# Rotary scores of latent attention: both roundings of the query stacked in one tile

**Profile.** How to read it: one execution, slowest core, us unless ns; L and a number is a source line. 1 busy time by engine, 2 the same in 40 slices (tenths; PEclk the granted TensorE clock), 3 DMA queues, 4 the chain that set the end, 5 groups by cost and what they waited for, 6 DMA issues and landing times.

```text
span 2122.1 us, 26402 instructions
## 1 busy us (share of the span) xinstructions
PE 2075.6 (98%) x9402; PEld 1716.3 (81%) x9402; DVE 1505.7 (71%) x1831; ACT 862.1 (41%) x1188; POOL 75.4 (4%) x85
## 2 busy tenths in 40 slices
PE   7999999999999989999999999999999999999998
PEld 6887888887788878888888888888788888888886
DVE  5876898788977777445544555435889889888866
ACT  4454322588833364223322333233333333333322
POOL 0000000011100000000000000012000000000000
PEclk9999999999999999999999999999999999999999
DMA  9986869600186746655666556666666457456442
GB/s 314 320 297 215 273 208 254 193 30 9 43 303 215 256 147 208 238 189 183 218 234 196 184 196 224 226 229 209 256 238 249 141 218 264 144 211 238 178 178 80
DMA packets 214353, 435.21 MB, mean 205 GB/s; under 512 B 30180, under 2 KB 69768, under 8 KB 205448
## 3 DMA queue, kind: packets, MB, share of 16 engines
q1 hardware_dynamic: 196136, 361.43, 50.9%
q0 software_dynamic: 16704, 67.11, 8.9%
q10 hardware_dynamic: 1440, 5.70, 0.7%
HBM read 367.09 MB, written 67.11 MB: 205 GB/s over the span
## 4 chain that ended last, share of the span: by engine, by line
PE 86%; DVE 7%; ACT 3%; DMA 2%; issue 2%; SPq 0%; DVEq 0%; ACTq 0%; POOLq 0%
PE bank L2144 11%; PE bank L2142 11%; PE bank L2143 11%; PE bank L2577 7%; PE bank L2579 7%; PE bank L2578 7%; PE bank L2129 6%; PE bank L2130 6%; PE bank L2131 6%; PE bank L2201 1%; PE bank L2203 1%; PE bank L2202 1%; PE bank L2627 1%; PE bank L2626 1%; PE bank L2628 1%
## 5 line engine op out<-in xcount | busy, mean ns | idle before, releaser
L1263 DVE TENSOR_TENSOR lo<-raw,hi 128x1024 fp32r<-128x1024 f32 (+2 forms) x234 | 276.5, 1185 | 375.7 <-ACT hi L723 373.7
L723 ACT ACTIVATE hi<-raw 128x1024 fp32r<-128x1024 f32 (+2 forms) x236 | 239.5, 1023 | 652.2 <-PE bank L2144 408.7
L2142 PE MATMUL bank<-h_hi,hi 128*128 128x512 f32 x1016 | 396.0, 390 | 0.0
L2144 PE MATMUL bank<-h_hi,lo 128*128 128x512 f32 x1016 | 395.3, 389 | 0.0
L2143 PE MATMUL bank<-h_lo,hi 128*128 128x512 f32 x1016 | 395.2, 389 | 0.0
L2577 PE MATMUL bank<-hi,y_use 128*128 128x512 f32 x784 | 307.1, 392 | 7.7 <-DVE acc L2025 3.8
L2579 PE MATMUL bank<-hi,y_use 128*128 128x512 f32 x784 | 305.6, 390 | 0.0
L2578 PE MATMUL bank<-lo,y_use 128*128 128x512 f32 x784 | 305.6, 390 | 0.0
L1206 ACT ACTIVATE hi<-w 128x1024 fp32r<-128x1024 f32 x168 | 178.3, 1062 | 295.9 <-PE bank L2579 217.5
L1949 DVE TENSOR_TENSOR lo<-w,hi 128x1024 fp32r<-128x1024 f32 x168 | 204.3, 1221 | 38.6 <-ACT hi L1206 37.7
L2142 PEld LDWEIGHTS bank<-h_hi,hi 128*128 128x128 f32 x1016 | 190.8, 188 | 40.0 <-issue 0.7
(11 more groups left out here) (321 smaller groups left out, 3105.9 us busy)
## 6 DMA issues: line engine op xcount, KB each, us to landing
raw<-in_w_ada SPq DMA_DIRECT2D x192, 512.0 KB, 5.0
raw<-in_w_mlp_in SPq DMA_DIRECT2D x128, 512.0 KB, 4.3
w<-in_w_mlp_out SPq DMA_DIRECT2D x128, 512.0 KB, 5.3
y_dram<-y_out POOLq DMA_DIRECT2D x32, 1792.0 KB, 8.4
y_use<-y_dram SPq DMA_DIRECT2D x53, 1024.0 KB, 8.9
raw<-in_w_in SPq DMA_DIRECT2D x32, 512.0 KB, 5.2
raw<-in_w_out SPq DMA_DIRECT2D x32, 512.0 KB, 4.8
raw<-in_w_in SPq DMA_DIRECT2D x48, 256.0 KB, 5.4
```

The costliest lines, as they stand in the source:

```text
L723: ins = nc.scalar.activation(dst, src, ACT.Copy)
L1263: ins = tt(dst, src, high.bitcast(F32), ALU.subtract)
L2142: mm(acc[n][:], wh, act_hi[:, k, :], start=first and q == 0, stop=False)
L2144: ins = mm(acc[n][:], wl, act_hi[:, k, :], start=False, stop=last and q == QROWS - 1)
```

**Timings so far.**

| what | value |
|---|---|
| time, median of 3 runs | 2124.38 us (2122.34 to 2126.33) |
| the profiled execution: its span | 2122.1 us |
| TensorE busy | 2075.6 us, 98% of the span, 9402 matmuls |
| VectorE busy | 1505.7 us, 71% |
| ScalarE busy | 862.1 us, 41% |
| granted TensorE clock | full in every slice of the span |
| the three rotary products, each | 32 matmuls, from about 492 to 571 us |

**Task.**

```python
def mla_blocked(q_nope, q_pe, k_nope, k_pe, v):
    # q_nope, k_nope, v (B,8,512,128), q_pe (B,8,512,64), k_pe (B,512,64) shared by all heads
    scale = 1.0 / math.sqrt(QK_B)
    def block(i):                       # 128 queries
        ...
        s = (jnp.einsum("bhqd,bhsd->bhqs", qn, k_nope)
             + jnp.einsum("bhqr,bsr->bhqs", qp, k_pe)).astype(jnp.float32) * scale
        p = jax.nn.softmax(s, axis=-1).astype(v.dtype)
        return jnp.einsum("bhqs,bhsd->bhqd", p, v)
    ...

def reference(...):
    mod = silu(c) @ w_ada + b_ada                      # six shifts, scales, gates
    proj = (rms_norm(x) * (1 + sc_a) + sh_a) @ w_in    # q_a, k_a, v_a, q_b, ckv, k_pe
    ...
    o_a = gqa_blocked(q_a, k_a, v_a)                   # 8 heads, 2 key heads, rotary
    q_nope, q_pe = q_b[..., :128], apply_rope_2d(q_b[..., 128:], cos_b, sin_b)
    kv = (rms_norm(ckv) @ w_kv_b).reshape(B, S, HB, 256)
    k_pe = apply_rope_2d(k_pe, cos_b, sin_b)
    o_b = mla_blocked(q_nope, q_pe, kv[..., :128], k_pe, kv[..., 128:])
    x = x + gt_a * rms_norm(concat(rms_norm(o_a), rms_norm(o_b)) @ w_out)
    h = rms_norm(x) * (1 + sc_m) + sh_m
    return x + gt_m * rms_norm(square(relu(h @ w_mlp_in)) @ w_mlp_out)
```

**Change tried.** The rounded and the remaining part of a head's 64 rotary rows now stand in the two halves of one 128-row tile (`qr_stack`), the high part in the rows where `q_rot` holds that head and the low part in the other half. `kr_hi` holds the rounded key in both halves, with no zeros; `kr_lo` is as before. A query tile takes two products with the same stationary tile: stack by `kr_hi` (high by high and low by high in one), and stack by `kr_lo` (its zeros meet the low part). The split of a pair becomes two ScalarE and two VectorE instructions of 64 partitions, in place of one each of 128 partitions. `kr_hi` takes one ScalarE instruction in place of two, and two memsets of GpSimd go.

```diff
--- before.py
+++ after.py
@@ -252,8 +252,8 @@
         k_nope = sb("k_nope", 68, [HEADS, T])
         v_lat = sb("v_lat", 84, [NT, HEADS, P])
         stage = {"v": (sb("v_hi", 108, [T], F32R), sb("v_lo", 110, [T], F32R)), "k": (kg_hi, kg_lo)}
-        for name, at in (("q", 100), ("qr", 178)):
-            stage[name] = (sb(f"{name}_hi", at, [2, T], F32R), sb(f"{name}_lo", at + 4, [2, T], F32R))
+        stage["q"] = (sb("q_hi", 100, [2, T], F32R), sb("q_lo", 104, [2, T], F32R))
+        qr_stack = sb("qr_stack", 178, [2, 2, T], F32R)
         o_hi, o_lo = sb("o_hi", 52, [KD, T], F32R), sb("o_lo", 84, [KD, T], F32R)
         h2_hi, h2_lo = sb("h2_hi", 52, [KD, T], F32R), sb("h2_lo", 84, [KD, T], F32R)
 
@@ -265,7 +265,7 @@
         q_rot = sb("q_rot", 168, [HEADS // 2, T])
         k_gqa = sb("k_gqa", 164, [2, T])
         v_gqa = sb("v_gqa", 168, [NT, 2, P])
-        kr_hi, kr_lo = sb("kr_hi", 156, [2, T], F32R), sb("kr_lo", 160, [2, T], F32R)
+        kr_hi, kr_lo = sb("kr_hi", 156, [T], F32R), sb("kr_lo", 160, [2, T], F32R)
         ckv = sb("ckv", 172, [KR, T])
         sq = sb("sq", 152, [T])
         sq_sum = sb("sq_sum", 148, [2, T])
@@ -414,6 +414,10 @@
 
             return {1: 0, 2: UNITS_D, 3: UNITS_D + 4}[b] + j
 
+        flat_rows = lambda x: x.rearrange("p a n -> p (a n)")
+        half_rows = (slice(0, ROPE_B), slice(ROPE_B, P))
+        qr_hi_at = lambda pair, m: qr_stack[half_rows[m], pair % 2, m, :]
+        qr_lo_at = lambda pair, m: qr_stack[half_rows[1 - m], pair % 2, m, :]
         block = ctx.enter_context(nc.Block())
 
         O_ORDER = [*range(KD // 2, KD), *range(KD // 2)]
@@ -897,8 +901,7 @@
                             nc.scalar.activation(tok[:, t, :], sets[0][t][:], ACT.Copy, scale=rstd[:, t, 0:1]).then_inc(copied, 1)
                     if j == 7 and b == 1:
                         act.wait_ge(kr_sum, 1)
-                        nc.scalar.activation(kr_hi[0:64, 0, :], tmp[0][0:64, :], ACT.Copy)
-                        nc.scalar.activation(kr_hi[64:128, 1, :], tmp[0][64:128, :], ACT.Copy).then_inc(kr_hi_done, 1)
+                        nc.scalar.activation(kr_hi[:], tmp[0][:], ACT.Copy).then_inc(kr_hi_done, 1)
             flat = lambda x: x.rearrange("p a n -> p (a n)")
 
             def stage_q(grp, h, H):
@@ -912,7 +915,8 @@
             def stage_k(h, pair=None):
 
                 if pair is not None:
-                    nc.scalar.activation(flat(stage["qr"][0][:, bass.ds(pair & 1, 1), :]), flat(q_rot[:, bass.ds(pair, 1), :]), ACT.Copy)
+                    for m in range(2):
+                        nc.scalar.activation(qr_hi_at(pair, m), q_rot[half_rows[m], pair, :], ACT.Copy)
                 nc.scalar.activation(flat(stage["k"][0][:, bass.ds(h & 1, 1), :]), flat(k_nope[:, bass.ds(h, 1), :]), ACT.Copy).then_inc(k_hi_done, 1)
 
             def values_hi(dst, g):
@@ -1522,8 +1526,8 @@
                             tt(tmp[0][:], tmp[0][:], tmp[1][:], ALU.add).then_inc(kr_sum, 1)
                         if j == 7:
                             dve.wait_ge(kr_hi_done, 1)
-                            tt(kr_lo[0:64, 0, :], tmp[0][0:64, :], kr_hi[0:64, 0, :].bitcast(F32), ALU.subtract)
-                            tt(kr_lo[64:128, 1, :], tmp[0][64:128, :], kr_hi[64:128, 1, :].bitcast(F32), ALU.subtract).then_inc(kr_ready, 1)
+                            tt(kr_lo[0:64, 0, :], tmp[0][0:64, :], kr_hi[0:64, :].bitcast(F32), ALU.subtract)
+                            tt(kr_lo[64:128, 1, :], tmp[0][64:128, :], kr_hi[64:128, :].bitcast(F32), ALU.subtract).then_inc(kr_ready, 1)
                             dve.wait_ge(kr_ready, 1)
                             fold(g_q)
                     elif heads:
@@ -1565,8 +1569,8 @@
 
                 dve.wait_ge(k_hi_done, h + 1)
                 if pair is not None:
-                    which = bass.ds(pair & 1, 1)
-                    tt(flat(stage["qr"][1][:, which, :]), flat(q_rot[:, bass.ds(pair, 1), :]), flat(stage["qr"][0][:, which, :]).bitcast(F32), ALU.subtract)
+                    for m in range(2):
+                        tt(qr_lo_at(pair, m), q_rot[half_rows[m], pair, :], qr_hi_at(pair, m).bitcast(F32), ALU.subtract)
                 which = bass.ds(h & 1, 1)
                 tt(flat(stage["k"][1][:, which, :]), flat(k_nope[:, bass.ds(h, 1), :]), flat(stage["k"][0][:, which, :]).bitcast(F32), ALU.subtract).then_inc(qk_ready, 1)
 
@@ -2362,11 +2366,9 @@
                 if grp:
 
 
-                    rh, rl = (cut(x, at // 2 % 2) for x in stage["qr"])
-                    krh, krl = (x[:, at % 2, :] for x in (kr_hi, kr_lo))
-                    mm(bank[t][:], rh, krh, start=False, stop=False)
-                    mm(bank[t][:], rh, krl, start=False, stop=False)
-                    ins = mm(bank[t][:], rl, krh, start=False, stop=True)
+                    both = qr_stack[:, at // 2 % 2, at % 2, t * P:(t + 1) * P]
+                    mm(bank[t][:], both, kr_hi[:], start=False, stop=False)
+                    ins = mm(bank[t][:], both, kr_lo[:, at % 2, :], start=False, stop=True)
                 ins.then_inc(s_done, 1)
 
             def turn_probs(t, H):
@@ -2654,8 +2656,6 @@
             pool.wait_ge(ones_ready, 1)
 
             pool.wait_ge(heads_out, HEADS)
-            own.step(nc.gpsimd.memset(kr_hi[64:128, 0, :].bitcast(F32), 0.0))
-            own.step(nc.gpsimd.memset(kr_hi[0:64, 1, :].bitcast(F32), 0.0))
             own.step(nc.gpsimd.memset(kr_lo[64:128, 0, :].bitcast(F32), 0.0))
             own.step(nc.gpsimd.memset(kr_lo[0:64, 1, :].bitcast(F32), 0.0))
```

**Estimate beforehand.** No single engine was taken to bound the latent-head stage: VectorE's order sets the pace from 520 to 568 us, TensorE leads from 484 to 520. 2124.4 - 2.3 + 2.4 = 2124.5 us, between 2120.5 and 2128.5.

**After the run.** Run time stayed within half a per cent, up by 0.21%.

| what | before | changed |
|---|---|---|
| time, median of 11 runs each | 2122.91 us (2121.51 to 2127.44) | 2129.68 us (2126.05 to 2134.47) |
| ratio to before, 95% interval | | 1.0021 [1.0012, 1.0029] |
| profiled execution: span | 2122.1 us | 2130.1 us |
| TensorE matmuls | 9402 | 9370 |
| first score product of line 2359 (now 2363) to first product of the output projection | 149.7 us | 154.6 us |

The account below looks back on a forecast made before the run.

Parts of the forecast that it names:

- the saved 7.3 us of TensorE work: Latent heads: one of three rotary products dropped for 32 query tiles; ten tiles on the chain, 2.3 us to win.
- the rest become waiting for VectorE: From 520 to 568 us, freed TensorE time turns into waiting for VectorE, which had only 1.5 us to spare.
- VectorE's four extra instructions: The `qr_lo` subtraction stands on the chain in all four head pairs; four more pieces of 0.59 us lose 2.4 us.
- about the same cost for ScalarE: Rotary split of each head pair: ScalarE gets about as much extra as VectorE's 2.4 us; 2.2 us in the slower case.
- slower case: Latent heads: nothing won on TensorE, extra splits delay ScalarE and VectorE in turn, 2.4 + 2.2 us; 2129 us.
- a longer wait of TensorE: Latent heads, 520 to 568 us: freed TensorE time becomes waiting; the sum holds no further cost for it.
- likeliest case: Whole kernel: gain and loss sum to about zero, 2124.5 us; within 0.2% had a chance of 0.75.

**Why the prediction came out on the edge.**

The main cause of the loss is VectorE's rotary split in two instructions per pair of heads in place of one. With that doubling alone added to the two stacked products, the kernel took 1.0018 of the time before (95% interval 1.0009 to 1.0028); with the split as one instruction on each engine ("single splits" below), the same two products took 0.9984 (0.9975 to 0.9993). "The stage" below runs from the first score product of all heads to the first product of the output projection.

- The prediction said that of the saved 7.3 us of TensorE work about 2.3 us lie on the chain of waits and are won. That held: with single splits the stage fell from 149.7 to 146.9 us, 2.8 us, and the ratio of the times stands for 1.5 to 5.3 us. The prediction had the rest become waiting for VectorE. Of that rest, 2.5 us show as longer waits of TensorE for ScalarE's probabilities, 6.8 us in place of 4.3; in the trace of the change these probabilities stand on the chain right behind VectorE's row maximum. Where the other 2.0 us went is not shown.
- The prediction put VectorE's four extra instructions on the path, as 4 x 0.59 = 2.4 us. The place was right, and this is the term that was mis-sized. 0.59 us is the spacing of 128-partition instructions, each starting before the one ahead has ended. The 64-partition ones did not overlap with each other, nor the key's subtraction with them: each of the three took 0.69 to 0.70 us. From the first low part to the next row maximum VectorE took 1.20 us and takes 2.09, 0.89 us more in a pair, 3.6 us in four. The trace of the kernel before had this price already: its two 64-partition subtractions into `kr_lo`, one for each half, started at 232.14 and 232.83 us, 0.69 us apart, and the next instruction at 233.56. The prediction read their length of 0.683 us and then priced the new instructions at the 0.59 us of the 128-partition ones. The Trainium skill has a rule for this, as a model: in "VectorE: DVE Perf Modes", section "Two Vector instructions with no wait between them", an instruction is held until all earlier ones have finished when its input or its output starts in another group of 32 partitions than the one before read or wrote. The trace agrees: with the subtraction alone in halves the spacings at the third pair are 0.70 us, with it whole 0.59. No run here makes two instructions without a change of the starting partition, so the price of the hold apart from that of the second instruction is read from these spacings alone.
- The prediction named about the same cost for ScalarE (2.2 us in its slower case) but left it out of the sum. With ScalarE's part alone in two the stage took 149.7 us, 2.8 more than with single splits, about 1 us of it by products at half speed behind a wait; the chain shows ScalarE ahead of VectorE at the first two of four pairs. In the times this is 0.9991 against 0.9984, with overlapping intervals.
- The prediction took a longer wait of TensorE to cost nothing beyond itself. But behind waits of 2.1 to 2.2 us the clock fell in three of four places, and score products cost 0.43 us in place of 0.23; the granted clock went from 1.00 to 0.95 in the window from 484 to 520 us and to 0.93 in that from 520 to 568. With eight idle products in each of these waits the clock stayed at 1.00 and the stage took 151.6 us, not 154.6. In the times this is 1.0012 against 1.0021, with overlapping intervals, so its size is read from one pair of traces.

The whole can be laid out in three differences of stages, which add up by construction: two products with single splits -2.8 us, the splits in halves at full clock +4.7 (151.6 - 146.9), the clock +3.0 (154.6 - 151.6), together +4.9 us. A run outside these differences tests them: with the splits in halves and the third product put back the stage took 157.1 us, 7.4 us more than before, where 4.7 + 3.0 = 7.7 stand in the list; the clock fell in two of the four places there and not in three, so the agreement is a rough one. The prediction had -2.3 and +2.4. Its slower case, the extra splits delaying ScalarE and VectorE in turn, gave 2129 us and came nearest to the 2129.68 measured. Its 4.6 us for the splits at full clock is close to the 4.7 measured, but that its sum came out is luck: it had nothing won on TensorE, where 2.8 us were won, and nothing lost by the clock, which cost 3.0.

The range ended at 2128.5 us, 1.2 us below the median of 2129.68, while the ratio of 1.0021 applied to the earlier median of 2124.38 gives 2128.8, 0.3 us above it; the interval of the ratio, from 1.0012, reaches into the range. So the time lies at its upper edge. The likeliest case had a change of +0.1 us, too low by about 4.4 us, and slower by over 0.2% had been given a chance of only 0.12.

**What to carry to other kernels.**

A product saved on TensorE is worth its share of the chain of waits, not its busy time; where two other engines hand operands over in a row, count each instruction added there at its start-to-start spacing in its new shape, not at the row of the old shape. An instruction on half the partitions took as long here as one on all (0.686 against 0.670 us on VectorE), and lost the overlap with its neighbours besides. A wait made longer on TensorE can cost more than itself: compare the granted clock by windows, and price products behind a long wait at both levels (0.23 and 0.43 us here).

**What the runs showed of the hardware.**

ScalarE's rows at the second pair, from the timelines of before and after (start us, us):

```profile
506.38 0.66 ACT L915 ACTIVATE qr_hi<-q_rot 128x512 fp32r<-128x512 f32 x1
506.91 0.65 ACT L916 ACTIVATE kg_hi<-k_nope 128x512 fp32r<-128x512 f32 x1
```

```profile
510.57 1.27 ACT L919 ACTIVATE qr_stack<-q_rot 64x512 fp32r<-64x512 f32 x2
511.85 0.63 ACT L920 ACTIVATE kg_hi<-k_nope 128x512 fp32r<-128x512 f32 x1
```

- ScalarE's two 64-partition copies into opposite halves of the partitions did not overlap: each was 0.63 us long, and in the trace of the change 1.28 us passed from the start of the first to the start of the next instruction behind the two (0.53 us for the one of 128 partitions before). So doubling them cost 0.75 us a pair, more than an instruction's own length.
- TensorE's clock stepped from 2.4 to 1.2 GHz, by products of 0.23 and 0.43 us, soon after waits that differ little: in the change after 2.22 us at the first pair, not after 2.21 us at the second; with only ScalarE's part doubled after 1.42 us at the first pair, not after 1.41 us at the second; not after 1.51 us in the kernel before and with single splits. The length of the wait alone does not settle it. The Trainium skill, "TensorE: Matmul & The Clock Gate", section "Part 1: The HAM clock gate (the "warmup" mystery)", says that the gate's events show just these two levels, half and full rate; the two spacings agree.
